# New work lists for all engines in the mixing stage of a hybrid encoder step

## The diff under test

The four lists are written in another order. No step is added or removed, no step computes anything else; the rotation of the four small banks follows the new order of TensorE's list. The lists of TensorE (PE), VectorE (DVE) and GpSimd (POOL) in full, ScalarE's (ACT) in the part up to unit 11:

```diff
 PE_WORK = work("""
-part:0:0 bkc part:0:1 stat part:0:2 part:0:3 part:1:0 part:1:1 part:1:2 part:1:3 tail sA:0 part:3:0 part:3:1 ba
-part:3:2 sB:0 part:3:3 sA:1 part:4:0 part:4:1 sB:1 part:4:2 part:4:3 part:5:0 dcol part:5:1 part:5:2 D:1 part:5:3 D:0
-part:6:0 part:6:1 part:6:2 part:6:3 btok:0 part:7:0 pT:0 part:7:1 D:2 pT:1 part:7:2 G:2 part:7:3 part:8:0 G:1 btok:1
-G:0 part:8:1 part:8:2 part:8:3 part:9:0 part:9:1 btok:2 part:9:2 oB:0 part:9:3 Y:2:2 Y:0:2 Z:0:2 Y:1:2 sB:2 Z:2:2 sB:3
-part:10:0 sA:2 sA:3 Y:2:4 part:10:1 Z:1:2 Y:0:4 kt:0 part:10:2 Y:1:4 Z:0:4 part:10:3 Z:2:4 part:11:0 part:11:1 pT:2
-Y:0:8 Z:1:4 pT:3 part:11:2 part:11:3 Y:2:8 QK:2 Y:1:8 Z:0:8 oB:1 Y:0:16 QK:0 Z:1:8 QK:1 Z:2:8 Z:0:16 part:12:0
-part:12:1 Y:1:16 part:12:2 part:12:3 part:13:0 Z:1:16 Y:2:16 Y:0:32 part:13:1 Y:1:32 part:13:2 Z:0:32 Z:2:16 Z:1:32
-part:13:3 part:14:0 cqk:0 cqx:0 Y:2:32 ctok:0 Y:0:64 part:14:1 Y:1:64 R:0 oC:0 cqk:1 cqx:1 Z:1:64 Z:0:64 vt:0
-part:14:2 ctok:1 vt:2 vn:0 part:14:3 Su:0 vt:1 o:0 kS:1 oC:1 R:1 ctok:2 part:15:0 on:0 lc vn:1 part:15:1 part:15:2
-part:15:3 cqk:2 cqx:2 kS:2 o:1 oC:2 Z:2:32 proj:0:0 cm:0 on:1 cm:1 proj:1:0 vn:2 cv:0 R:2 cv:1 kt:1 o:2 proj:0:1 kt:2
-proj:1:1 on:2 proj:0:2 Su:1 proj:1:2 proj:0:3 proj:1:3 proj:1:4 proj:0:4 proj:0:5 proj:0:6 proj:1:5 proj:1:6 proj:0:7
-proj:1:7 Su:2
+part:0:0 part:0:1 bkc stat part:0:2 part:0:3 part:1:0 part:1:1 part:1:2 part:1:3 sA:0 tail part:3:0 sB:0 part:3:1 ba
+part:3:2 part:3:3 sA:1 part:4:0 sB:1 part:4:1 part:4:2 part:4:3 part:5:0 dcol part:5:1 part:5:2 D:1 part:5:3 D:0
+part:6:0 part:6:1 btok:0 part:6:2 part:6:3 pT:0 part:7:0 part:7:1 pT:1 D:2 part:7:2 part:7:3 G:2 G:1 part:8:0 btok:1
+G:0 part:8:1 part:8:2 part:8:3 part:9:0 part:9:1 part:9:2 btok:2 oB:0 Y:2:2 Y:0:2 Z:0:2 sB:2 part:9:3 Y:1:2 sB:3 Z:2:2
+part:10:0 sA:2 sA:3 Z:1:2 part:10:1 part:10:2 Y:2:4 part:10:3 Y:0:4 kt:0 Y:1:4 Z:0:4 Z:2:4 part:11:0 part:11:1 Y:0:8
+pT:2 pT:3 part:11:2 Z:1:4 Y:2:8 QK:2 Z:0:8 Y:1:8 part:11:3 oB:1 QK:0 Y:0:16 Z:1:8 QK:1 Z:2:8 Z:0:16 part:12:0 Y:1:16
+part:12:1 part:12:2 Z:1:16 Y:2:16 part:12:3 Y:0:32 part:13:0 part:13:1 Y:1:32 Z:0:32 part:13:2 Z:2:16 Z:1:32 part:13:3
+part:14:0 cqk:0 cqx:0 ctok:0 Y:2:32 part:14:1 Y:0:64 Y:1:64 R:0 oC:0 cqk:1 cqx:1 vt:0 Z:1:64 Z:0:64 part:14:2 vt:2
+ctok:1 vn:0 part:14:3 Su:0 vt:1 o:0 kS:1 oC:1 part:15:0 R:1 ctok:2 vn:1 on:0 part:15:1 lc part:15:2 part:15:3 cqk:2
+cqx:2 kS:2 Z:2:32 o:1 oC:2 proj:0:0 cm:0 on:1 cm:1 vn:2 proj:1:0 cv:0 cv:1 R:2 o:2 kt:1 proj:0:1 proj:1:1 kt:2 on:2
+proj:0:2 Su:1 proj:1:2 proj:0:3 proj:1:3 proj:1:4 proj:0:4 proj:0:5 proj:0:6 proj:1:5 proj:1:6 proj:0:7 Su:2 proj:1:7
 """)
 ACT_WORK = work("""
-hi:1:0 rstd hi:1:1 bkv hi:2:0 hi:3:0 hi:3:1 hi:4:0 hi:4:1 gx tap:2 hi:5:0 hi:5:1 hi:6:0 hi:6:1 tap:3 ex:0 ex:1 hi:7:0
-hi:7:1 silu:2 silu:3 eD:1 hi:8:0 hi:8:1 tap:0 pTv:0 btv:0 eD:2 pTv:1 hi:9:0 btv:1 hi:9:1 kn lm:1 lm:2 lm:0 hi:10:0
-hi:10:1 btv:2 tap:1 tap:4 oBv:0 silu:0 silu:1 hi:11:0 qq:0 qq:1 ex:2 ed hi:11:1 ex:3 ktv:0 hi:12:0 pTv:2 pTv:3 hi:12:1
...
+hi:1:0 bkv rstd hi:1:1 hi:2:0 hi:3:0 hi:3:1 hi:4:0 hi:4:1 gx tap:2 hi:5:0 hi:5:1 tap:3 hi:6:0 ex:0 hi:6:1 hi:7:0 eD:1
+ex:1 silu:2 hi:7:1 silu:3 hi:8:0 pTv:0 tap:0 eD:2 btv:0 silu:0 hi:8:1 pTv:1 hi:9:0 hi:9:1 kn lm:1 lm:2 lm:0 hi:10:0
+btv:1 btv:2 tap:1 oBv:0 hi:10:1 silu:1 hi:11:0 qq:0 qq:1 tap:4 ex:2 ed ex:3 hi:11:1 ktv:0 hi:12:0 pTv:2 hi:12:1 pTv:3
...
 """)
 DVE_WORK = work("""
-lo:1:0 out:0 lo:1:1 lo:2:0 lo:3:0 out:1 lo:3:1 out:2 lo:4:0 g1 lo:4:1 g2 out:3 sAv:0 sAv:1 conv:2:0 conv:2:1 lo:5:0
-sBv:0 lo:5:1 out:4 sBv:1 mx:0 lo:6:0 conv:3:1 ndc lo:6:1 out:5 conv:3:0 pr:0 lmx:0 lo:7:0 lmx:1 out:6 lo:7:1 conv:0:0
-lo:8:0 conv:0:1 kd:2 lmx:2 lo:8:1 kd:1 kd:0 lo:9:0 lo:9:1 out:7 U:1 out:8 U:0 U:2 W:1 W:2 W:0 lo:10:0 y:2:2 y:0:2
-conv:1:0 z:0:2 z:2:2 y:1:2 sBv:2 conv:1:1 sBv:3 sAv:2 y:2:4 lo:10:1 sAv:3 mx:1 z:1:2 y:0:4 lo:11:0 out:9 y:1:4 z:0:4
-pr:1 lo:11:1 z:2:4 conv:4:0 y:0:8 lo:12:0 out:10 z:1:4 y:2:8 aT:2 y:1:8 z:0:8 lo:12:1 y:0:16 aT:0 z:1:8 aT:1 out:11
-z:2:8 rotv:0 lo:13:0 y:1:16 conv:4:1 z:0:16 out:12 lo:13:1 z:1:16 rotv:1 y:2:16 lo:14:0 conv:5:0 conv:5:1 z:2:16 cqv:0
-lo:14:1 cqw:0 ctv:0 out:13 Rv:0 cqv:1 z:0:64 qs:1 cqw:1 z:1:64 ctv:1 qd:1 lo:15:0 kSv:1 oq:0 Rv:1 qs:2 ctv:2 lo:15:1
-out:14 lo:16:0 lo:16:1 og:0 out:15 cqw:2 cqv:2 qd:2 lo:17:0 kSv:2 oq:1 lo:17:1 cmv:0 cmv:1 og:1 zg:0 cg:0 gg:0 Rv:2
-oq:2 cg:1 gg:1 zg:1 og:2 zg:2 lx Suv:1 res:0 Suv:2
+lo:1:0 out:0 lo:1:1 lo:2:0 lo:3:0 lo:3:1 out:1 out:2 lo:4:0 g1 lo:4:1 g2 out:3 sAv:0 sAv:1 conv:2:0 lo:5:0 lo:5:1
+conv:2:1 sBv:0 out:4 sBv:1 mx:0 conv:3:1 lo:6:0 conv:3:0 ndc lo:6:1 out:5 lmx:0 pr:0 lo:7:0 lo:7:1 lmx:1 out:6 lo:8:0
+conv:0:0 conv:0:1 lmx:2 kd:2 lo:8:1 kd:1 kd:0 lo:9:0 out:7 lo:9:1 out:8 U:1 W:1 U:0 U:2 W:2 W:0 lo:10:0 y:2:2 y:0:2
+conv:1:0 z:0:2 conv:1:1 sBv:2 y:1:2 sBv:3 sAv:2 z:2:2 lo:10:1 sAv:3 mx:1 y:2:4 out:9 z:1:2 y:0:4 lo:11:0 z:0:4 pr:1
+y:1:4 lo:11:1 conv:4:0 z:2:4 y:0:8 z:1:4 out:10 aT:2 lo:12:0 y:2:8 z:0:8 y:1:8 lo:12:1 aT:0 y:0:16 z:1:8 lo:13:0
+out:11 aT:1 y:1:16 z:2:8 rotv:0 z:0:16 y:2:16 conv:4:1 out:12 lo:13:1 z:1:16 rotv:1 lo:14:0 conv:5:0 conv:5:1 z:2:16
+cqw:0 cqv:0 ctv:0 lo:14:1 Rv:0 cqv:1 z:0:64 cqw:1 z:1:64 out:13 lo:15:0 qd:1 ctv:1 qs:1 kSv:1 oq:0 out:14 lo:15:1 qs:2
+Rv:1 ctv:2 lo:16:0 og:0 lo:16:1 out:15 cqv:2 qd:2 lo:17:0 cqw:2 kSv:2 oq:1 lo:17:1 cmv:0 cmv:1 cg:0 zg:0 gg:0 cg:1
+Rv:2 oq:2 gg:1 og:1 zg:1 og:2 zg:2 lx Suv:1 res:0 Suv:2
 """)
 POOL_WORK = work("""
-pad:2 pad:3 ug:1 ug:0 pad:0 last:3 last:2 pad:1 ug:2 pad:4 last:0 pad:5 last:1 last:4 last:5 sl:0 sl:1 store:r2 sl:2
-sl:3 sl:4 sl:5 sl:6 sl:7 store:g1 store:btok store:lc store:r1 store:g2
+pad:2 ug:1 ug:0 pad:3 pad:0 pad:1 ug:2 last:3 last:2 last:0 last:1 last:4 pad:4 pad:5 last:5 sl:0 sl:1 sl:2 sl:3 sl:4
+sl:5 sl:6 sl:7 store:r2 store:g1 store:btok store:lc store:r1 store:g2
 """)
```

More of the change, by code:

```diff
@@ new lines @@
+ex:1 silu:2 hi:7:1 silu:3 hi:8:0 pTv:0 tap:0 eD:2 btv:0 silu:0 hi:8:1 pTv:1 hi:9:0 hi:9:1 kn lm:1 lm:2 lm:0 hi:10:0
+btv:1 btv:2 tap:1 oBv:0 hi:10:1 silu:1 hi:11:0 qq:0 qq:1 tap:4 ex:2 ed ex:3 hi:11:1 ktv:0 hi:12:0 pTv:2 hi:12:1 pTv:3
+tap:5 oBv:1 hi:13:0 swap:0 hi:13:1 swap:1 hi:14:0 silu:4 y:0:32 hi:14:1 y:1:32 as:1 as:0 z:0:32 z:1:32 silu:5 hi:15:0
+y:2:32 y:0:64 y:1:64 oCv:0 as:2 vtv:0 hi:15:1 vnv:0 vtv:2 Suv:0 vtv:1 osq:0 hi:16:0 qq:2 sh:0 oCv:1 sh:1 rno:0 lcv
+hi:16:1 vnv:1 gs hi:17:0 zs hi:17:1 osq:1 oCv:2 z:2:32 rno:1 csq:0 csq:1 vnv:2 crn:0 crn:1 osq:2 sh:2 ktv:1 sh:3 rno:2
@@ L116 @@
+sh:4 sh:5 hx sh:6 ktv:2 sh:7
 """)
 DVE_WORK = work("""
-lo:1:0 out:0 lo:1:1 lo:2:0 lo:3:0 out:1 lo:3:1 out:2 lo:4:0 g1 lo:4:1 g2 out:3 sAv:0 sAv:1 conv:2:0 conv:2:1 lo:5:0
-sBv:0 lo:5:1 out:4 sBv:1 mx:0 lo:6:0 conv:3:1 ndc lo:6:1 out:5 conv:3:0 pr:0 lmx:0 lo:7:0 lmx:1 out:6 lo:7:1 conv:0:0
-lo:8:0 conv:0:1 kd:2 lmx:2 lo:8:1 kd:1 kd:0 lo:9:0 lo:9:1 out:7 U:1 out:8 U:0 U:2 W:1 W:2 W:0 lo:10:0 y:2:2 y:0:2
-conv:1:0 z:0:2 z:2:2 y:1:2 sBv:2 conv:1:1 sBv:3 sAv:2 y:2:4 lo:10:1 sAv:3 mx:1 z:1:2 y:0:4 lo:11:0 out:9 y:1:4 z:0:4
```

## The computation

```python
def token_mix(h, w_in, ...):
    (u_qkv, z_a, b_a, a_a, q_b, k_b, v_b, q_c, k_c, v_c, g_c) = split_cols(h @ w_in, IN_SIZES)
    u_conv, conv_new = causal_conv(u_qkv, conv_buf, conv_w)      # 4 taps, then silu
    # A: gated delta rule, 4 heads of 128: a triangular solve per chunk, then a state update
    qa = l2norm(qa) * DK_A ** -0.5;  ka = l2norm(ka)
    s_gdn_new, oa = chunk_scan(gdn_chunk, s_gdn, (qa, ka, va, g, beta))
    oa = rmsnorm(oa, gdn_norm) * silu(z_a)
    # B: softmax attention with a relative bias, 4 heads of 64
    ob = band_attn_prompt(qb, kb, vb, rel_bias)   # or band_attn_sample with a cache
    # C: retention with rotary positions, 4 heads of 64
    s_ret_new, oc = chunk_scan(ret_chunk, s_ret, (rope(q_c), rope(k_c), vc))
    oc = head_layernorm(oc) * silu(g_c)
    return concatenate([oa, ob, oc]) @ w_out, ...

def gdn_chunk(S, q, k, v, g, beta):
    ...
    m = a_low + eye(L)
    sol = triangular_solve(m, rhs, lower=True, unit_diagonal=True)
```

## Baseline

| | |
|---|---|
| median of 3 runs | 1370.32 us (1369.37 to 1373.06) |
| time of the profiled execution | 1371.87 us |
| span of the profiled execution | 1370.1 us |
| PE (TensorE matmuls) busy | 1351.1 us, 99% |
| PEld (TensorE weight loads) busy | 1314.9 us, 96% |
| DVE (VectorE) busy | 815.0 us, 59% |
| ACT (ScalarE) busy | 653.7 us, 48% |
| POOL (GpSimd) busy | 124.4 us, 9% |
| chain that ended last | PE 93%, DVE 3%, ACT 2% |

### Profiler output for the unedited kernel

How to read it: one execution, slowest core, us unless ns; L and a number is a source line. 1 busy time by engine, 2 the same in 40 slices (tenths; PEclk the granted TensorE clock), 3 DMA queues, 4 the chain that set the end, 5 groups by cost and what they waited for, 6 DMA issues and landing times.

```text
span 1370.1 us, 25567 instructions
## 1 busy us (share of the span) xinstructions
PE 1351.1 (99%) x10657; PEld 1314.9 (96%) x10657; DVE 815.0 (59%) x1026; ACT 653.7 (48%) x832; POOL 124.4 (9%) x186
## 2 busy tenths in 40 slices
PE   8999999999999999999999999999999999999997
PEld 7999999998898999999999999999989899999997
DVE  5555545498876655554555554456988765555432
ACT  6333334466687533333443333434766864333433
POOL 0200001030003200000120000013000040000010
PEclk9999999999999999999999999999999999999999
DMA  6744445533324544435565444555423244444452
GB/s 201 238 153 153 124 130 149 169 110 93 94 73 142 154 143 146 151 115 150 168 188 180 147 152 119 152 143 158 120 83 95 93 133 154 152 142 135 124 145 77
DMA packets 228028, 190.13 MB, mean 139 GB/s; under 512 B 6109, under 2 KB 225670, under 8 KB 227942
## 3 DMA queue, kind: packets, MB, share of 16 engines
q1 hardware_dynamic: 225278, 181.13, 43.5%
q0 software_dynamic: 2416, 7.55, 1.9%
q10 hardware_dynamic: 248, 0.27, 0.1%
HBM read 184.92 MB, written 5.59 MB: 139 GB/s over the span
## 4 chain that ended last, share of the span: by engine, by line
PE 93%; DVE 3%; ACT 2%; issue 0%; DMA 0%; POOL 0%; DVEq 0%; SPq 0%; ACTq 0%; POOLq 0%
PE psum L741 23%; PE psum L743 23%; PE psum L742 23%; PE psum L898 5%; PE psum L900 4%; PE psum L899 4%; PE psum L843 2%; PE psum L848 1%; PE psum L923 1%; PE psum L925 1%; PE psum L924 1%; DMA tok<-in_x_sample 0%; ACT lm L1414 0%; DVE Vn L1857 0%; PE psum L1017 0%
## 5 line engine op out<-in xcount | busy, mean ns | idle before, releaser
L1195 ACT ACTIVATE whi<-raw 128x2048 fp32r<-128x2048 f32 (+1 forms) x154 | 260.7, 1693 | 533.3 <-PE psum L743 527.8
L741 PE MATMUL psum<-hh,whi 128*128 128x320 f32 x1408 | 437.2, 311 | 3.5 <-DVE wlo L1596 3.2
L1596 DVE TENSOR_TENSOR wlo<-raw,whi 128x2048 fp32r<-128x2048 f32 (+1 forms) x154 | 310.8, 2018 | 217.8 <-ACT whi L1195 217.7
L742 PE MATMUL psum<-hl,whi 128*128 128x320 f32 x1408 | 436.2, 310 | 0.0
L743 PE MATMUL psum<-hh,wlo 128*128 128x320 f32 x1408 | 436.2, 310 | 0.0
L741 PEld LDWEIGHTS psum<-hh,whi 128*128 128x128 f32 x1408 | 265.4, 188 | 5.4 <-DVE wlo L1596 3.4
L742 PEld LDWEIGHTS psum<-hl,whi 128*128 128x128 f32 x1408 | 265.4, 188 | 0.1
L743 PEld LDWEIGHTS psum<-hh,wlo 128*128 128x128 f32 x1408 | 265.3, 188 | 0.0
L741 PE MATMUL psum<-act_hi,whi 128*128 128x320 f32 x704 | 217.9, 309 | 0.0
L742 PE MATMUL psum<-act_lo,whi 128*128 128x320 f32 x704 | 217.4, 309 | 0.0
L743 PE MATMUL psum<-act_hi,wlo 128*128 128x320 f32 x704 | 217.4, 309 | 0.0
(11 more groups left out here) (350 smaller groups left out, 1416.8 us busy)
## 6 DMA issues: line engine op xcount, KB each, us to landing
raw<-in_w_ffn_up SPq DMA_DIRECT2D x44, 1024.0 KB, 5.3
raw<-in_w_ffn_down SPq DMA_DIRECT2D x64, 704.0 KB, 4.7
raw<-in_w_ffn_gate SPq DMA_DIRECT2D x43, 1024.0 KB, 5.3
raw<-in_w_in SPq DMA_DIRECT2D x30, 1024.0 KB, 5.4
raw<-in_w_out SPq DMA_DIRECT2D x8, 1024.0 KB, 5.1
bias_copies<-bias_row POOLq DMA_DIRECT2D x2, 768.0 KB, 6.8
tok<-in_x_prompt SPq DMA_DIRECT2D x2, 512.0 KB
raw<-in_w_ffn_gate SPq DMA_DIRECT2D x2, 512.0 KB, 7.4
```

The source lines that it names most:

```text
L741: pe.matmul(out, wh, hi[:, k0 + k, :], start=start and k == 0, stop=False)
L742: pe.matmul(out, wh, lo[:, slot[k] if slot else k0 + k, :], start=False, stop=False)
L1195: ins = A(whi[:, slot_of(u), 0:n], raw[:, u % RAW, 0:n], ACT.Copy)
L1596: V.tensor_tensor(wlo[:, s, 0:n], raw[:, u % RAW, 0:n], whi[:, s, 0:n].bitcast(F32), ALU.subtract).then_inc(lo_done, 1)
```

## Forecast, written ahead of the run

TensorE was taken to bound the mixing stage; per layer 1.3 us plus 0.2 gained minus 0.5 for new waits, twice, gives 2 us, perhaps 3 with hidden stalls: 1367.8 us, 8 in 10 between 1363.5 and 1372.5.

## On the chip

The edit cost 0.92% of the run time.

| | before | after |
|---|---|---|
| median | 1370.09 us (1369.37 to 1373.06) | 1383.04 us (1381.80 to 1384.97) |
| ratio to before, 95% interval | | 1.0092 [1.0072, 1.0111] |
| time and span of the profiled execution | 1371.87 us, 1370.1 us | 1381.80 us, 1380.0 us |

Each median is of four executions, one more of the kernel before than above. The new lists made the kernel slower, by 13 us. The page after has the same number of matmuls as before, but ScalarE (ACT) has more work: 8 instructions and 11.5 us more than before (832 instructions, 653.7 us). All 8 are loads of ScalarE's function tables, four in each layer, of 1.28 us each.

What follows compares the result with a forecast made beforehand.

Steps and rivals of the forecast that it cites:

- reaches them sooner: VectorE, mixing stage: W:1 before U:0, about 1.9 us in time spent waiting for exponentials, brings Y:0:2 and Z:0:2 earlier.
- The floor: Both mixing stages: the change can win only TensorE's idle time, 6.3 us of 1370, so about 1364 us at best.
- The wait of 1.3 us on z: TensorE's sB waits for a bank z:0:2 drains; with sB:3 behind Y:0:2 the 1.3 us per layer should go.
- VectorE's gain: Mixing stage: W:1's earlier place, about 1.9 us, pays for moving part:9:3 behind Y, about 2 us no longer covering W.
- The wait of 1.0 us on y: TensorE's Z:0:2 waits for VectorE's y:0:2; the 1.0 us per layer stays, as Y:0:2 and Z:0:2 still stand side by side.
- The way to the other side: Three convolution taps ahead of out:5 and earlier btok:0: TensorE waits 2 to 3 us per layer; about 1373 us.

## Review

### Why the prediction was wrong

The prediction was 1367.8 us, 2.5 us faster than the kernel before it (1370.3 us); measured were 1383.04 us, 13 us slower, a ratio of 1.0092 [1.0072, 1.0111].

**The main cause** is the place of one word in ScalarE's list. `silu:0` was moved ahead of `kn` and `lm`, the logarithm and the exponentials on which VectorE's `U` and `W`, and then TensorE, depend. It leaves the silu table in ScalarE, so three loads of function tables, 1.28 us each and 3.84 us per layer, came into that chain; the exponentials of token tile 0 ended at 327.94 us in place of 325.17 us, and TensorE waited 2.0 us in each layer, ahead of `btok:2`, for a PSUM bank that VectorE's step `U:2` drains, a wait that the kernel before did not have. With `silu:0` alone put back the kernel took 1375.6 us, 1.0034 of before, so about 7.9 of the 13 us went. With `silu:0` alone moved in the kernel before, it took 1381.2 us, 1.0075 of before, with a new wait of 3.6 us on `U`. With the new lists kept and one load ahead of `kn` in place of three inside `kn` and `lm`, it took 1376.3 us, so the loads cost the time, not the silu. The wait itself is less than what the loads cost: between the profiled executions of the new lists and of the run with `silu:0` put back lie 6.8 us (spans of 1380.0 and 1373.2 us), and TensorE's idle time in the two stages differs by 2.0 us (11.3 against 9.3 us). Most of the rest is put down here to the granted clock, which was 0.52 and 0.63 in the two windows from 330 to 342 us with the new lists and 1.00 with `silu:0` put back; no run isolates it.

**The step that failed** is the term that VectorE "reaches them sooner" (the two steps for which TensorE waits), because `W:1` was moved ahead of `U:0` into time that VectorE spent waiting for the exponentials. The move was made as said: `W:1` ran from 325.48 us, before `U:0`. But the sum took the end of the exponentials, the event that released `U:0`, from the trace of before and held it there. It belongs to ScalarE, whose list was changed as well and which the prediction didn't go through. So VectorE began `y:0:2`, for which TensorE waits, not sooner but 1.0 us later than before (334.19 against 333.20 us). With `silu:0` alone put back it began at 331.83 us, 1.4 us sooner: without the loads VectorE does reach them sooner. The reason given is only part of that: in the trace before, VectorE waited 0.64 us for the exponentials ahead of `U:0`, not the 1.9 us that `W:1` takes, and `kn` itself began 1.1 us sooner in that run (318.26 against 319.38 us). An order that is new on all engines can move every releaser; each one on the chain has to be placed anew, on the engine that gives it. That a load would come could have been found without the chip: the lists, and the variable in which the kernel notes the table that is in, say that silu now came between `eD:2`, which uses the table of logarithm and exponential, and `kn`. That there would be three, the lists do not say.

The Trainium skill's page "ScalarE: Activation LUTs" (section "Table sets: the hidden batching unit") says that calls are to be batched by table set, and that one set holds both exponential and logarithm, so that one load serves both. The trace agrees with the first: one silu among users of the other table brought four more loads in each layer. It differs from the second: without a load of that set by name, the logarithm and the exponential of `kn` each took a load of their own (318.26 and 319.88 us); with one load by name ahead of them, one served both.

**The floor** of about 1364 us counted TensorE's idle time in the two stages, 6.3 us, as all that could be won. It left out the granted clock, which had fallen in the kernel before, too, and nothing bounds the loss. Idle time grew by 5.0 us of the 9.9 us between the profiled spans. For the clock there is an estimate only: in the first layer it was 0.52 and 0.63 in the two windows of 6 us from 330 to 342 us, where it was 0.97 and 0.75 before. Six times the shortfalls, 5.1 against 1.7 us, gives roughly 3.4 us of TensorE's full speed lost; in the second layer, by the windows from 1002 to 1014 us (0.84 and 0.59, before 0.72 and 0.99), it is 3.4 against 1.7 us, roughly 1.7 us. The prediction had no term for the clock.

**The wait of 1.3 us on z**, ahead of `sB` for a bank that VectorE's `z:0:2` must drain, was to go, and it went: in the new kernel no `sB` waits any more. It gave nothing that lasts. Two quarters of a unit that TensorE did between the small products before stand elsewhere now: `part:9:2` no longer lies between `btok:2` and `oB:0`, and `part:9:3` was moved from ahead of `Y` to behind `Z:0:2`, so that TensorE comes to these small products before ScalarE and VectorE are ready. With the table loads out of the chain, TensorE waited 1.0 us for btv ahead of `oB:0` and 1.4 us for y ahead of `Z:0:2`, where the kernel before waited 1.0 us ahead of `Z:0:2` and 1.3 us ahead of `sB`. The prediction had VectorE's gain pay for the move of `part:9:3`: VectorE gave `y:0:2` 1.4 us sooner in that run, but TensorE stood at `Z:0:2` 1.9 us sooner. That the two quarters are the reason is read from the lists and traces; no run put them back.

**The wait of 1.0 us on y**, ahead of `Z:0:2`, was to stay, and it stayed; it was 0.6 us behind the longer waits, and 1.4 us with `silu:0` put back.

**The way to the other side** that was named, three taps of `conv:3:0` ahead of `out:5` with `btok:0` earlier, was not what happened: TensorE was busy throughout from 257 to 324 us in both kernels, and the new one was 1.15 us ahead at `part:8:1` (316.47 against 317.62 us). New waits of half a microsecond and more did come, in places that were not looked at: `lo:10:1` behind `sAv:2` and `z:2:2` (0.5 us), and the 1.9 us copy `hx` ahead of the `sh:6` that `proj` needs (0.7 us), in each layer. With these two and `silu:0` put back the kernel took 1372.7 us, 1.0016 [1.0005, 1.0026] of before, some 2.5 us less than with `silu:0` put back alone. The other 2 us are open.

### What to carry to other kernels

When the orders of several engines change at once, take each wait on the chain to the engine that ends it, and place that event by the new list of that engine; a gain on one engine that leans on a release time of the old trace is not a gain yet. On ScalarE, go through the new list once for its function tables: a function of another set between two users of one set costs its loads in both directions, and a step that asks for no table by name may cost one load per function. Where an engine is busy 98% of a stage, a reorder can win little more than its idle time and what its clock loses there, but it can lose more than that: each new wait, and the clock behind it.

### What the hardware showed that was not expected

- Logarithm and exponential on 12 numbers per row, back to back, took a table load each (1.28 us) behind a silu, and the load of the table that has both came as a third; loaded once by name ahead of them, one of 1.28 us did, and `kn` ran in 0.3 + 0.2 + 0.2 us.
- The load was all there was to pay: the next instruction began 0.02 us after it (318.26 + 1.28 = 319.54, then 319.56 us). The Trainium skill's page "ScalarE: Activation LUTs" (section "What ACT_TABLE_LOAD costs") gives 1283 ns for a load, which the trace bears out, and a drain of about 1380 ns on top; here no such time stands behind any of the three, nor ahead of the second and third, so the measured cost of a switch is 1.28 us.
- TensorE's granted clock fell to 0.50, the lower of its levels (1.2 GHz), after TensorE had been idle for 1.95 us and, four transposes later, for 1.03 us, and it stayed there until about 340 us, although TensorE was busy for most of that time from 331 us on. With `silu:0` alone put back TensorE was idle for 1.0 and 1.4 us at the same place in both layers, and the clock stayed at 1.00 from 330 to 342 us in the first but was 0.72 from 1002 to 1008 us in the second, so waits of one size do not always bring the fall. Matmuls of 128x320 followed each other at 0.27 us in the stretch at half the clock and at 0.15 us behind it.
